# Hybrid decoder layer on eight cores: the prefix superblocks of the RWKV pass are prepared by a plan of 22 pieces of their own

**Profile.** The page is one execution under the profiler, slowest core; times in us unless marked ns, Lnnn a source line. Parts: engine busy times, 40 slices in busy tenths (PEclk is TensorE's granted clock), DMA queues, the critical chain, the costliest instruction groups (busy, mean ns, idle before and its releaser), DMA issues.

```text
span 2665.2 us, 85517 instructions; the slowest of 8 cores (2655.4 to 2665.2 us)
## 1 busy us (share of the span) xinstructions
PE 2003.6 (75%) x35760; PEld 1245.6 (47%) x35760; DVE 1710.2 (64%) x2826; ACT 1655.5 (62%) x3312; POOL 689.6 (26%) x1152
## 2 busy tenths in 40 slices
PE   2677887778777877777777776368784778888897
PEld 1355555555555556655555555234442333333333
DVE  2677667766677667777777777434452673949493
ACT  3787777877788878877777776354441542626141
POOL 0333223331233313322221221023336500212131
PEclk9778888888878988978888787578996899999998
DMA  5010110000110010000000001513328912011101
GB/s 167 33 34 3 35 34 35 19 19 34 35 34 9 29 34 12 19 19 18 18 18 18 18 2 58 133 43 77 84 54 144 162 36 75 20 63 32 56 9 48
DMA packets 56921, 119.53 MB, mean 45 GB/s; under 512 B 6816, under 2 KB 30368, under 8 KB 56544
## 3 DMA queue, kind: packets, MB, share of 16 engines
q1 hardware_dynamic: 26016, 94.15, 10.3%
q0 software_dynamic: 30528, 19.90, 5.8%
HBM read 116.62 MB, written 17.30 MB: 50 GB/s over the span
## 4 chain that ended last, share of the span: by engine, by line
PE 36%; DVE 25%; ACT 21%; issue 12%; DMA 3%; POOL 2%; POOLq 1%; DVEq 0%; SPq 0%; ACTq 0%
PE pall L532 12%; PE pall L1681 6%; PE pall L565 5%; DVE TT L968 2%; ACT xsq L746 2%; PE pall L1226 2%; DVE t L943 2%; PE pall L1295 2%; DVE hd L1778 2%; DVE cB L1778 2%; ACT NL L819 1%; DVE At L941 1%; DVE t L930 1%; POOL wu L1195 1%; ACT NL L824 1%
## 5 line engine op out<-in xcount | busy, mean ns | idle before, releaser
L532 PE MATMUL pall<-uT,w_in_bf 128*128 128x256 bf16 (+2 forms) x1872 | 338.8, 339 | 23.7 <-DVE kbuf L910 21.4
L1673 PE MATMUL pall<-u2T,wu 128*128 128x512 bf16 x1408 | 328.2, 389 | 23.1 <-DVE hal L1776 17.6
L532 PEld LDWEIGHTS pall<-uT,w_in_bf 128*128 128x128 bf16 x1872 | 182.4, 104 | 161.2 <-issue 60.2
L565 PE MATMUL pall<-NL 64*64 64x64 bf16 x9360 | 210.5, 200 | 45.8 <-ACT NL L824 16.3
L565 PEld LDWEIGHTS pall<-NL 64*64 64x64 bf16 x9360 | 186.9, 116 | 112.6 <-issue 110.7
L968 DVE TENSOR_TENSOR TT<-pall,TT 128x512 bf16<-128x512 f32 x325 | 208.4, 681 | 47.3 <-PE pall L565 46.4
L766 ACT ACTIVATE tmp<-pall,pc 128x256 f32<-128x256 f32 (+2 forms) x234 | 132.0, 571 | 153.5 <-PE pall L532 152.2
L1673 PEld LDWEIGHTS pall<-u2T,wu 128*128 128x128 bf16 x1408 | 134.5, 99 | 192.1 <-issue 48.4
L1063 POOL COPY carry<-tmp 128x1 f32<-128x1 f32 x234 | 43.5, 186 | 686.4 <-ACT tmp L766 685.8
L565 PE MATMUL pall<-TT,NL 64*64 64x64 bf16 x5200 | 146.9, 208 | 86.0 <-DVE TT L968 70.5
L819 ACT ACTIVATE NL<-pall 128x512 bf16<-128x512 f32 x325 | 193.0, 605 | 20.1 <-PE pall L565 20.0
(11 more groups left out here) (238 smaller groups left out, 5012.2 us busy)
## 6 DMA issues: line engine op xcount, KB each, us to landing
xb<-xl SPq DMA_DIRECT2D x65, 512.0 KB, 4.1
hb<-hmid SPq DMA_DIRECT2D x33, 512.0 KB, 3.5
wu<-w_up POOLq DMA_DIRECT2D x176, 64.0 KB, 3.6
xbc<-xl SPq DMA_DIRECT2D x18, 512.0 KB, 7.5
hmid<-xrc SPq DMA_DIRECT2D x17, 512.0 KB, 3.5
out<-hb SPq DMA_DIRECT2D x16, 512.0 KB, 2.7
w_dn_bf<-w_down POOLq DMA_DIRECT2D x22, 256.0 KB, 20.4
kbuf<-w_in SPq DMA_DIRECT2D x4, 896.0 KB, 5.8
```

Source lines behind the costliest of these rows:

```text
L532: ins = e.matmul(b[:, 0:W], w_in[:, dk, cc * 128:(cc + 1) * 128], uT[:, dk, 0:W], start=(dk == 0), stop=(dk == 7))
L565: ins = e.matmul(b[sub64(s), f64(h) if rcol is f3 else h64(h)], left[(sub64(s),) + lcol(h)], right[(sub64(s),) + rcol(h)], start=True, sto ...
L1673: ins = e.matmul(bm[:, :], wu[fc][:, dk, wo:wo + 128], u[:, dk, 2:514], start=(dk == 0), stop=(dk == 7))
```

**Old kernel.**

| | value |
|---|---|
| median of 3 runs | 2673.55 us (2673.26 to 2676.08) |
| the profiled execution | 2666.74 us |
| span of its slowest core | 2665.2 us |
| PE (TensorE) busy | 2003.6 us (75%) |
| DVE (VectorE) busy | 1710.2 us (64%) |
| ACT (ScalarE) busy | 1655.5 us (62%) |
| POOL (GpSimd) busy | 689.6 us (26%) |

**Computes.**

```python
def rwkv7_step(S, inp):
    r, w, k, v, a, b = inp
    sa = jnp.einsum('bhij,bhj->bhi', S, a)
    S = S * w[:, :, None, :] + sa[..., None] * b[:, :, None, :] + v[..., None] * k[:, :, None, :]
    return S, jnp.einsum('bhij,bhj->bhi', S, r)

def rwkv7_mixer(p, mu, w0, w_dec_up, a0, a_up, g_up, k_k, k_a, r_k, lnx_w, lnx_b):
    p = p + (shift_right(p, 1) - p) * mu                 # token shift
    r, k, v, wd, ad, gd = jnp.split(p, [...], axis=-1)
    w_log = -jax.nn.softplus(-(w0 + jnp.tanh(wd) @ w_dec_up)) - 0.5
    decay = jnp.exp(-jnp.exp(w_log))
    a = jax.nn.sigmoid(a0 + ad @ a_up)
    g = jax.nn.sigmoid(gd) @ g_up
    kk = heads(k * k_k)
    kk = kk / jnp.maximum(jnp.sqrt(jnp.sum(kk * kk, axis=-1, keepdims=True)), 1e-12)
    k = k * (1.0 + (a - 1.0) * k_a)
    xs = (r_h, w_h, k_h, v_h, -kk, kk * a_h)             # by head, 8 heads of 64
    _, y = lax.scan(rwkv7_step, S0, xs)
    ...                                                  # group norm, bonus, gate

u = rms_norm(h, norm1_w)
p = u @ w_in                                             # 1024 -> 14 column blocks of 128 for RWKV
```

**Patch.** The piece numbers that were written out in the code of every engine come from a table now. Full superblocks have the numbers of before. Prefix superblocks have 22 pieces, one for each step: at most one projection in a piece (piece 10 has two) and the last one in piece 18 instead of 9; the norms of the later chunks in piece 2 and those ahead in 21, each with its scaling in the same piece; the low-rank products in 6, 7 and 8; the chains of the four head pairs in 11, 14, 18 and 20 instead of 12, 14, 16 and 18. For head pairs 0, 1 and 2 the exponentials stand one piece behind the Ln, in a block of their own. No instruction is added or taken away. The same tables are used for the preparation of the first superblock.

```diff
@@ -383,21 +383,36 @@
 
 
 
-    NPIECE = 20
+    FULL_PLAN = dict(
+        pieces=20, sums=(0, 18), scaled=(1, 19), turned=2, low=5, g0=19,
+        proj={3: [12, 13], 4: [4, 5], 5: [6, 7], 8: [8, 9], 9: [10, 11], 10: [0, 1], 11: [2, 3]},
+        lora={6: [0], 7: [1], 8: [2], 9: [3]}, square={10: 0, 12: 1, 14: 2, 16: 3}, scan={10: 0, 11: 1, 13: 2, 15: 3},
+        key={10: 0, 12: 1, 14: 2, 16: 3}, ln={11: 0, 13: 1, 15: 2, 17: 3}, exp={11: 0, 13: 1, 15: 2, 17: 3},
+        chain={12: 0, 14: 1, 16: 2, 18: 3})
+    PREFIX_PLAN = dict(
+        pieces=22, sums=(2, 21), scaled=(2, 21), turned=3, low=5, g0=20,
+        proj={4: [12], 5: [4], 7: [8], 10: [5, 9], 13: [6], 14: [10], 15: [7], 18: [11]},
+        lora={6: [0], 7: [1], 8: [2, 3]}, square={8: 0, 11: 1, 15: 2, 18: 3}, scan={8: 0, 9: 1, 15: 2, 17: 3},
+        key={9: 0, 11: 1, 15: 2, 18: 3}, ln={9: 0, 12: 1, 16: 2, 19: 3}, exp={10: 0, 13: 1, 17: 2, 19: 3},
+        chain={11: 0, 14: 1, 18: 2, 20: 3})
     PAIR_STEPS = 11
+
+    def plan(t):
+        return FULL_PLAN if t >= FULL_SB else PREFIX_PLAN
 
     def pairs_of(t):
         return [(t, j, [c for c in (2 * j, 2 * j + 1) if c < SBS[t][1]]) for j in range((SBS[t][1] + 1) // 2)]
 
     ALL_PAIRS = [(t, j, n % 2, cs) for n, (t, j, cs) in enumerate(pr for t in range(NSB) for pr in pairs_of(t))]
-    STEPS = [(None, None, 0, [(0, i)]) for i in range(NPIECE)]
+    STEPS = [(None, None, 0, [(0, i)]) for i in range(plan(0)["pieces"])]
     for t in range(NSB):
         mine = [pr for pr in ALL_PAIRS if pr[0] == t]
         steps = len(mine) * PAIR_STEPS
         for s in range(steps):
             pr = mine[s // PAIR_STEPS]
             n = ALL_PAIRS.index(pr)
-            todo = [(t + 1, i) for i in range(NPIECE) if i * steps // NPIECE == s] if t + 1 < NSB else []
+            count = plan(t + 1)["pieces"]
+            todo = [(t + 1, i) for i in range(count) if i * steps // count == s] if t + 1 < NSB else []
             STEPS.append((ALL_PAIRS[n - 1] if n else None, pr, s % PAIR_STEPS, todo))
     STEPS += [(ALL_PAIRS[-1], None, k, []) for k in range(8)]
@@ -409,12 +424,10 @@
 
     def proj_of(t, i):
 
-        f = is_full(t)
-        return {3: [12, 13] if f else [12], 4: [4, 5], 5: [6, 7], 8: [8, 9], 9: [10, 11],
-                10: [0, 1] if f else [], 11: [2, 3] if f else []}.get(i, [])
+        return plan(t)["proj"].get(i, [])
 
     def proj_order(t):
-        return [cc for i in range(NPIECE) for cc in proj_of(t, i)]
+        return [cc for i in range(plan(t)["pieces"]) for cc in proj_of(t, i)]
 
     def proj_index(t, cc):
         return sum(len(proj_order(s)) for s in range(t)) + proj_order(t).index(cc)
@@ -437,15 +450,15 @@
         return got + (some(t + 1, 0) if i == ahead and t + 1 < NSB else [])
 
     def x_sums(t, i):
-        return x_part(t, i, 0, 0, 18)
+        return x_part(t, i, plan(t)["sums"][0], 0, plan(t)["sums"][1])
 
     def x_scaled(t, i):
-        return x_part(t, i, 1, 0, 19)
+        return x_part(t, i, plan(t)["scaled"][0], 0, plan(t)["scaled"][1])
 
     def x_turned(t, i):
         if t > 0 and i == 0:
             return [(t, c) for c in range(min(SBS[t][1], 2))]
-        return x_part(t, i, 2, 1, None)
+        return x_part(t, i, plan(t)["turned"], 1, None)
 
     def sub64(s):
         return slice(64 * s, 64 * s + 64)
...
@@ -798,6 +809,10 @@
                     q.wait_ge(*d_Kt[t - 1, hp + 2])
                     q.wait_ge(*k_w[t - 1, hp + 2])
                 e_x.done(e.activation(out=halves(ex[hp % 2], n), in_=c_[:, :, 0:64], func=AF.Exp, scale=-CW)._wait_ge(*cl[t, hp]), (t, hp))
+            hp = plan(t)["exp"].get(i)
+            if hp is not None:
+                r = rn[hp % 2][:, 0:W]
+                c_ = gaps(clb[hp % 2], n)
                 ins = e.activation(out=r, in_=r, func=AF.Exp, scale=-0.5, bias=kc[:, L15:L15 + 1])
                 k_rn.done(ins._wait_ge(*k_ln[t, hp]), (t, hp))
                 e_p.done(e.activation(out=halves(ep[hp % 2], n), in_=c_[:, :, 1:65], func=AF.Exp, scale=CW), (t, hp))
@@ -912,20 +927,20 @@
                 pj.done(ins._wait_ge(*pj_tmp[t, cc]), (t, cc))
                 if full and 8 <= cc < 12:
                     d_bl.done(e.tensor_copy(out=Vt[p][:, cc - 8, 0:W], in_=dst)._wait_ge(*pj[t, cc]), (t, cc))
-            if i == 5:
+            if i == plan(t)["low"]:
                 if t > 0:
                     q.wait_ge(*p_al[t - 1, 3])
                 lo_a.done(e.tensor_copy(out=lo_bf[64:128, 0:W], in_=ppL[64:128, 0:W])._wait_ge(*pj[t, 12]), t)
-            if i in (10, 11, 13, 15):
-                hp = {10: 0, 11: 1, 13: 2, 15: 3}[i]
+            hp = plan(t)["scan"].get(i)
+            if hp is not None:
                 if hp >= 2:
                     q.wait_ge(*(e_r if full else e_c)[t, hp - 2])
                 elif t > 0:
                     q.wait_ge(*(e_r if is_full(t - 1) else e_c)[t - 1, hp + 2])
                 ins = e.tensor_tensor_scan(out=clb[hp % 2][:, 0:n * 130], data0=reset[:, 0:n * 130], data1=lwbuf[:, hp, 0:n * 130], initial=0.0, op0=ALU.mult, op1=ALU.add)
                 cl.done(ins._wait_ge(*s_lw[t, hp]), (t, hp))
-            if i in (12, 14, 16, 18):
-                hp = (i - 12) // 2
+            hp = plan(t)["chain"].get(i)
+            if hp is not None:
                 r, w = rn[hp % 2][:, 0:W], t1[hp % 2][:, 0:W]
                 ins = e.scalar_tensor_tensor(out=w, in0=r, scalar=1e12, in1=kbuf[:, hp, 0:W], op0=ALU.min, op1=ALU.mult)
                 k_t1.done(ins._wait_ge(*k_rn[t, hp]), (t, hp))
...
```

More of the change, by code:

```diff
@@ L516, in prep @@
                     p_x.done(ins, (t, c))
-            if i in (6, 7, 8, 9):
+            for hp in plan(t)["lora"].get(i, ()):
                 q.wait_ge(*lo_t[t])
                 q.wait_ge(*lo_a[t])
-                hp = i - 6
                 ws = slice(hp * 128, (hp + 1) * 128)
@@ L538, in prep @@
                 p_gq.done(e.matmul(b[:, 0:W], gup[:, hp * 128:(hp + 1) * 128], sg_bf[:, 0:W], start=True, stop=True), (t, hp))
-            if i in (11, 13, 15, 17):
-                hp = (i - 11) // 2
+            hp = plan(t)["ln"].get(i)
+            if hp is not None:
                 q.wait_ge(*k_sq[t, hp])
@@ L779, in prep @@
                 s_gq.done(ins._wait_ge(*p_gq[t, hp]), (t, hp))
-            if i in (10, 12, 14, 16):
-                hp = (i - 10) // 2
+            hp = plan(t)["square"].get(i)
+            if hp is not None:
                 q.wait_ge(*pj[t, 4 + hp])
@@ L1063, in prep @@
                 pj_cy.done(e.tensor_copy(out=carry[1 - t % 2][:, cc:cc + 1], in_=tmp[z % 2][:, W:W + 1]), (t, cc))
-            if i in (10, 12, 14, 16):
-                hp = (i - 10) // 2
+            hp = plan(t)["key"].get(i)
+            if hp is not None:
                 f = kf[hp % 2][:, 0:W]
@@ L1079, in prep @@
                 k_kf.done(e.tensor_tensor(out=f, in0=kbuf[:, hp, 0:W], in1=f, op=ALU.mult)._wait_ge(*k_a1[t, hp]), (t, hp))
-            if i == 19:
+            if i == plan(t)["g0"]:
                 q.wait_ge(*e_c[t, 3])
```

**After the run.** Change in run time: +0.6%.

The changed kernel is slower by 0.6%: the ratio to the kernel before is 1.006, with a 95% interval of 1.0034 to 1.0085. Three of its five executions ran with a lower granted clock on one die and are left out of the ratio (they make the median of all five 2723.3 us); the other two took 2691.23 and 2689.79 us, against a median of 2673.55 us before. The profiled executions took 2691.23 us after and 2666.74 us before.

The account below looks back on a forecast made before the run. No engine was taken as full in prefix superblocks; the chain ran on TensorE in the first pair, on ScalarE and VectorE in the second. 2673.5 - 39 (11 x 3.6) + 2 = 2636 us, range 2600 to 2671 us.

Parts of the forecast that it names:

- What bounds the kernel: Prefix superblocks: no engine full; the chain runs on TensorE through the first pair's levels, on ScalarE and VectorE through the second.
- 7.1 were named as the most: Four batched projections, 1.78 us each, leave the stretch TensorE bounds for the second pair's steps: at most 7.1 us a superblock.
- four ScalarE copies, 2.8 us: Second pair's steps: the four moved projections cost ScalarE four token-shift copies of 0.695 us, 2.8 us.
- halving the gain: About half of the 7.1 us a superblock counted as kept, since every step has a round trip between engines that stays.
- 3.6 us a superblock: Gain counted as kept in each of eleven superblocks prepared beside running steps: 39 us less in all.
- The way to the other side: Before the next superblock's transposes TensorE waits for two VectorE products, 2 x 1.17 us, eleven times: 2700 us; slower 0.13.
- The first preparation: Preparation of the first superblock has nothing beside it and is stretched by the staggering: 1 to 2 us more.

**Why the prediction was wrong.**

The kernel was forecast at 2636 us, 39 us less for eleven superblocks and 2 us more at the start; it is slower by 0.6% (ratio to the kernel before 1.006, interval 1.0034 to 1.0085).

**The main cause.** Column block 11's projection was put into piece 18 of 22, between the last two additions of the second pair's levels, together with head pair 2's chain of four products, and ahead of it in the orders of VectorE and GpSimd. Those engines work in order, so the chain, and behind it the last addition, wait for TensorE's eight matmuls and ScalarE's copy. Moving this one projection from piece 18 to piece 12, and nothing else, takes the kernel to 2640.1 us (ratio 0.9893, interval 0.9871 to 0.9916) and a prefix superblock from 86.4 to 81.8 us, where it took 84.8 before the change. The loss has two parts. VectorE waits for the copy (1.5 us) and combines the block (0.75 us). And GpSimd, held 6.8 us by the same copy, is released at the moment when the chain starts: three products that take about 0.7 us alone took 1.65, 1.64 and 1.78 us. With GpSimd's order alone turned round in this piece, the stretch between the two additions fell from 9.5 to 6.4 us and the kernel took 2665.6 us (ratio 0.9943); with VectorE's order alone turned round, 4.8 us and 2659.8 us (ratio 0.9931).

**What bounds the kernel: right.** The forecast said that no engine was full and that the first pair's steps were held by TensorE's batched projections. Spread, they let the first pair reach its step 10 after 33.5 us instead of 42.6. That is 9.1 us, where 7.1 were named as the most; the batch of two in piece 10 and the first chain in piece 11 then gave most of it back (11.1 us to the next masking, 3.4 before).

**The step that failed.** The cost of the four projections in the second pair's steps was put at four ScalarE copies, 2.8 us, inside the idle time of a ScalarE with 17.75 us to spare in 90. That is the price in ScalarE's busy time; what stands behind a projection in each engine's order and waits with it was put at nothing, apart from halving the gain. What projection 11 cost was its round trip through TensorE, ScalarE and VectorE in the order of every engine that touches it, and the meeting of VectorE and GpSimd behind it: 5.2 us between two additions, measured by taking it away. For all the spread projections the two sides can be read against the kernel that has every other part of the change but bunches them. There the second pair's first masking comes after 49.4 us of the superblock, in the changed kernel after 44.6; from there to the next superblock it takes 34.4 us, in the changed kernel 41.9. So the spreading gained 4.8 us ahead of the second pair, within the 7.1 us named as the most, and cost 7.5 us in it, where 2.8 us of idle time had been charged. Idle time in the sum of a stretch says nothing of whether the instruction behind the wait is the one that the next level needs.

**The size of what was there.** 3.6 us a superblock were forecast. With projection 11 early, a superblock is 3.06 us shorter than before (84.84 to 81.78). The one late projection costs 4.65 us against that: 4.65 - 3.06 = 1.6 us a superblock slower, 15.9 us over ten measured in the traces. But the 3.06 us are not the spreading alone: with all projections bunched and the rest of the change in place a superblock is already 1.1 us shorter than before (83.8), which leaves 2.0 us for the spreading, where 3.6 were forecast. The number forecast, 2636 us, is near the 2640.1 us of another kernel than the one that was changed, and that is in part luck.

**The way to the other side: right engine, wrong place.** It was to be a wait of TensorE for the last head pair's chain ahead of the next superblock's transposes. From the second pair's decay product to the next masking the time grew by 1.0 us only (4.32 to 5.36). The wait came one head pair earlier, and at the last addition. That the 2700 us named for this case lie near the 2690.5 us measured is luck.

**The first preparation: right as a sum.** 1 to 2 us more were forecast; the first masking comes 1.2 us later. With the chains alone put back it comes 6.9 us earlier than in the changed kernel, so the 1.2 us are what is left of larger terms that were not split. Superblock 0 was counted among the eleven that gain. It is 4.4 us longer than before, and still 2.4 us longer with projection 11 early; why is not shown.

**Ruled out.** With the chains' pieces alone put back the kernel took 2681.1 us (ratio 1.0049): the long stretch vanished at the last addition (2.9 us) and came back where the chain of head pair 1 shares piece 15 with a projection (8.9 us instead of 3.1). With the norms alone put back it was not faster either (ratio 1.0127, interval 1.0049 to 1.0206), and a superblock took 86.6 us in both kernels on the four cores compared. With all projections bunched again it took 2666.9 us (ratio 0.9975), though the chain of head pair 2 stayed between the last two additions. TensorE's order is no cause either: with VectorE's order alone turned round it was unchanged, and the stretch fell to 4.8 us. Between the last two additions the projection without the chain adds 1.4 us to the 1.5 us of before, the chain without the projection 2.7 us, and both together 8.0 us.

**What to carry to other kernels.**

When work is moved between the steps of engines that run in order, price it by its round trip and by what stands behind it in every queue, not by busy time: a piece whose result crosses engines should not share a step with a chain that a later level needs, or should stand behind that chain. A more even load is worth little if a single piece stands in front of the addition that everything waits for; moving that one piece was worth 50 us here, more than the whole plan lost. Look also at which other engine the same wait holds, since what it does on release may collide.

**What the runs showed of the hardware.**

VectorE's products with two SBUF inputs and GpSimd's products don't slow each other a little: one waits for the other. In piece 18 of the changed kernel the two engines take turns (start, duration):

```profile
616.58 1.73 POOL L1102 TENSOR_TENSOR Kt<-kf,ep 128x512 bf16<-128x512 f32 x1
617.21 1.64 DVE L958 TENSOR_TENSOR t<-t,ep 128x512 f32<-128x512 f32 x1
...
618.86 1.26 POOL L1102 TENSOR_TENSOR Kt<-kf,ep 128x512 bf16<-128x512 f32 x1
618.89 1.78 DVE L959 SCALAR_TENSOR_TENSOR Bt<-t,pc,albuf 128x512 bf16<-128x512 f32 x1
```

Three of VectorE's products ended 0.55, 0.54 and 0.55 us after the end of the GpSimd product beside them (at 616.63, 618.31 and 620.12 us), and so took 1.65, 1.64 and 1.78 us instead of 0.75, 0.69 and 0.75. GpSimd's ended 1.14 and 1.13 us after the VectorE product beside them, and took 1.59 and 1.73 us where 1.29 and 1.26 are seen alone. Where GpSimd's started 0.03 us ahead (618.86), it took its 1.26 us and VectorE's bore the whole wait.

How often the two meet depends on the order of the pieces. With GpSimd's order alone turned round, the chain's second product (L956) no longer met GpSimd's: its mean over 190 to 1000 us fell from 977 to 752 ns. The first (L945) met them more and rose from 907 to 1078 ns.

The Trainium skill, page "SBUF — State Buffer", section "Who interferes with whom", says that a VectorE instruction with two SBUF inputs and a GpSimd instruction that reads SBUF contend for a shared port pair, which is locked for one of them at a time. The trace agrees: each of the products above ends a fixed time, 0.54 to 0.55 us on VectorE and 1.13 to 1.14 us on GpSimd, after the other engine's.

The granted clock did not rank the kernels. The changed kernel, the slower one, had 0.869 and 0.866 on the two dies against 0.849 and 0.850 before; the fastest, with projection 11 early, had 0.874 and 0.876. TensorE was busy 72%, 75% and 75% of the span in these three. So a higher clock in a profile is a sign neither of a gain nor of a loss; what raised it is not shown here.
